# Gate rows by transposes instead of products with the identity, and an exponential issued ahead of attention

## The edit

The eight products of `gate_rows` become eight transposes of the same broadcast column, with the same identity and the same destinations. On ScalarE one exponential of a 128 x 1 column of the identity, into a column of the small statistics tile, is issued before the last values are copied out of PSUM ahead of attention.

```diff
             hi(gu1(10), na_hi)
             act.wait_ge(gu_used, C + gu1(8).n + 1)
             hi(gu1(11), hi_gu[:, 0, :, :])
+            act.activation(st[:, 22:23], ident[:, 0:1], ACT.Exp)
             evac_v(gu1(9), 0)
             act.wait_ge(gu_lo, C + 2 * (GU_L1 + 12))
...
                 for kt in range(KD):
-                    mm = pe.matmul(turn_mix[:, kt // 4, (kt % 4) * P:(kt % 4) * P + P], gcol[:, kt:kt + 1].to_broadcast([P, P]),
-                                   ident[:, :], start=True, stop=True)
+                    mm = pe.transpose(turn_mix[:, kt // 4, (kt % 4) * P:(kt % 4) * P + P], gcol[:, kt:kt + 1].to_broadcast([P, P]),
+                                      ident[:, :])
                 mm.then_inc(g_mm, 1)
```

## What the kernel has to compute

```python
m = silu(cond) @ w_mod + b_mod                   # 6 modulation vectors of 1024 per layer and stream
...
h = h + m[:, 2] * mixer(...)                     # layer 0: conv/pool; layer 1: neighbourhood attention
...
h = h + m[:, 5] * channel_mix(...)               # layer 0: SwiGLU; layer 1: top-2-of-8 SwiGLU experts
...
logits = jnp.concatenate([s_loc, s_ctx], axis=-1)
p = jax.nn.softmax(logits, axis=-1)              # 16 heads
```

## The kernel as it stood

| | us |
|---|---|
| median of 3 runs | 1907.08 (1905.47 to 1907.67) |
| the profiled execution: time / span | 1907.58 / 1905.7 |
| TensorE matmul busy | 1841.8 (97%) |
| VectorE busy | 1329.8 (70%) |
| ScalarE busy | 1038.2 (54%) |
| chain that ended last: share of TensorE | 90% |
| TensorE busy in the gate rows, 96 matmul records | 11.9 |

### Profiler output for the unedited kernel

How to read it: one execution, slowest core, us unless ns; L and a number is a source line. 1 busy time by engine, 2 the same in 40 slices (tenths; PEclk the granted TensorE clock), 3 DMA queues, 4 the chain that set the end, 5 groups by cost and what they waited for, 6 DMA issues and landing times.

```text
span 1905.7 us, 26019 instructions
## 1 busy us (share of the span) xinstructions
PE 1841.8 (97%) x9713; PEld 1482.0 (78%) x9713; DVE 1329.8 (70%) x1263; ACT 1038.2 (54%) x886; POOL 49.2 (3%) x48
## 2 busy tenths in 40 slices
PE   5999999999999999979999999999999999999997
PEld 2678777777788897768877777888888888888886
DVE  4454644355555445668876668889899899888996
ACT  3232424333434345547665547667677676776764
POOL 0000021000000001200000000000000000000000
PEclk8899999999999999989999999999999999999999
DMA  9653498876854354258967779999999899999993
GB/s 325 243 190 110 144 331 300 298 269 228 281 176 154 133 178 132 56 211 316 379 224 266 271 249 354 376 335 381 356 351 371 320 387 357 343 375 339 372 351 147
DMA packets 271962, 523.19 MB, mean 275 GB/s; under 512 B 32258, under 2 KB 78016, under 8 KB 271872
## 3 DMA queue, kind: packets, MB, share of 16 engines
q1 hardware_dynamic: 270656, 517.91, 76.2%
q0 software_dynamic: 1216, 4.02, 0.5%
HBM read 516.83 MB, written 5.04 MB: 274 GB/s over the span
## 4 chain that ended last, share of the span: by engine, by line
PE 90%; DVE 4%; DMA 2%; issue 1%; ACT 1%; SPq 1%; DVEq 1%; POOL 0%; ACTq 0%
PE pg L1659 18%; PE pg L1661 18%; PE pg L1660 18%; PE py L1659 8%; PE py L1660 8%; PE py L1661 8%; PE turn_mix L1646 2%; PE py L1966 2%; PE turn_mix L2029 1%; PE turn_mix L1990 1%; DVE lo_gu L948 1%; DVE scr L983 1%; PE py L2004 1%; DMA raw_gu<-in_w_mod_dram 1%; PE turn_mix L1713 1%
## 5 line engine op out<-in xcount | busy, mean ns | idle before, releaser
L948 DVE TENSOR_TENSOR lo_gu<-raw_gu,hi_gu 128x2048 fp32r<-128x2048 f32 x302 | 681.0, 2289 | 221.3 <-ACT hi_gu L584 220.7
L584 ACT ACTIVATE hi_gu<-raw_gu 128x2048 fp32r<-128x2048 f32 x302 | 564.6, 1908 | 149.2 <-DMA raw_gu<-in_w_ff_up_dram 70.7
L1659 PE MATMUL pg<-hi_gu,a_hi 128*128 128x512 f32 x1256 | 503.8, 401 | 8.7 <-issue 3.8
L1661 PE MATMUL pg<-lo_gu,a_hi 128*128 128x512 f32 x1256 | 491.4, 391 | 0.0
L1660 PE MATMUL pg<-hi_gu,a_lo 128*128 128x512 f32 x1256 | 490.9, 391 | 0.0
L956 DVE TENSOR_TENSOR lo_d<-raw_d,hi_d 128x2048 fp32r<-128x2048 f32 x132 | 301.6, 2285 | 85.2 <-ACT hi_d L599 85.2
L599 ACT ACTIVATE hi_d<-raw_d 128x2048 fp32r<-128x2048 f32 x132 | 252.3, 1912 | 174.8 <-PE py L1661 107.7
L1659 PEld LDWEIGHTS pg<-hi_gu,a_hi 128*128 128x128 f32 x1256 | 236.7, 188 | 74.7 <-issue 25.7
L1661 PEld LDWEIGHTS pg<-lo_gu,a_hi 128*128 128x128 f32 x1256 | 236.3, 188 | 51.5
L1660 PEld LDWEIGHTS pg<-hi_gu,a_lo 128*128 128x128 f32 x1256 | 237.1, 189 | 46.5 <-issue 0.5
L1659 PE MATMUL py<-hi_d,hT 128*128 128x512 f32 x616 | 242.0, 393 | 0.2 <-DVE hT L1208 0.2
(11 more groups left out here) (327 smaller groups left out, 1744.1 us busy)
## 6 DMA issues: line engine op xcount, KB each, us to landing
raw_gu<-in_we_gate_dram SPq DMA_DIRECT2D x224, 512.0 KB, 5.4
raw_gu<-in_we_up_dram SPq DMA_DIRECT2D x224, 512.0 KB, 6.4
raw_d<-in_we_down_dram SPq DMA_DIRECT2D x112, 1024.0 KB, 6.7
raw_gu<-in_w_mod_dram SPq DMA_DIRECT2D x96, 512.0 KB, 5.7
raw_gu<-in_w_ff_gate_dram SPq DMA_DIRECT2D x44, 512.0 KB, 7.6
raw_gu<-in_w_ff_up_dram SPq DMA_DIRECT2D x44, 512.0 KB, 8.4
raw_d<-in_w_ff_down_dram SPq DMA_DIRECT2D x22, 1024.0 KB, 10.3
raw_gu<-in_w_qkv_dram SPq DMA_DIRECT2D x40, 512.0 KB, 4.6
```

Source lines behind the costliest of these rows:

```text
L584: act.activation(dst[:, 4 * h:4 * h + 4, :], raw_gu[:, u.raw_slot, 4 * h:4 * h + 4, :], ACT.Copy).then_inc(gu_hi, 1)
L948: dve.tensor_tensor(lo_[:, k, :], raw_gu[:, u.raw_slot, k, :], hi_[:, k, :].bitcast(F32), ALU.subtract).then_inc(gu_lo, 1)
L1659: pe.matmul(dst, a[0], b[0], start=first, stop=False)
L1661: return pe.matmul(dst, a[0], b[1], start=False, stop=last)
```

## Measured

New time over old: 0.9961, so close to no change.

| | before | after |
|---|---|---|
| median of 7 runs each, us | 1906.87 (1903.22 to 1909.18) | 1900.10 (1898.25 to 1901.17) |
| ratio after / before, 95% interval | | 0.9961 (0.9952 to 0.9970) |
| span of the profiled execution, us | 1905.7 | 1896.8 |

The change makes the kernel 6.8 us faster by the medians, and 5.7 to 9.2 us by the interval of the ratio (0.0030 and 0.0048 of 1906.87).

A forecast was written before the change was run, and what follows sets the result against it. TensorE was taken to bound the kernel where the change acts, busy 97% of the span. Gate rows 5.4 us plus table load 0.9 us make 6.3 us, less about 0.5 us: 1907.1 - 5.8 = 1901.3 us, range 1898.8 to 1905.0 us.

The forecast's parts named there:

- Eight transposes cost half of eight float32 products, by the spacing of records: Gate-row calls: eight transposes cost 0.88 us against 1.78 us for eight products, saving 0.9 us a call, 5.4 us for six.
- Nearly all of it reaches the end, as the stages behind are led by TensorE: Stages behind the six gate-row calls: TensorE leads and weight prefetch follows it, so nearly all 5.4 us reach the end.
- the DMA stream of the experts would take the gain back: Experts: the DMA stream, busy nearly all the time, keeps the time near 1905 us; chance 0.17 for within 0.2%.
- Two of the calls stand just behind a wait for VectorE: Two gate-row calls, behind VectorE's low half of the hidden tile: TensorE's work follows, so their saving should hold.
- The table load, moved into idle time, gives another 0.9 us: Start of attention: the load moves free into ScalarE's 5.79 us of idle time ahead of the last value copy, gaining 0.9 us.
- The load lasts 1.28 us, and only one stands in front of the exponentials: Start of attention: a 1.28 us table load precedes the first exponential; copies between exponentials already run without a load.
- About 0.5 us is lost in later waits: Later waits, no place named: about 0.5 us is taken off the summed saving of 6.3 us.

## Afterwards

### Why the prediction was right, and where it missed

The prediction said 1901.3 us, in a range of 1898.8 to 1905.0 us; 1900.1 us was measured. The main cause of the measured gain is TensorE's time in the six gate-row calls. Each call went from 16 matmul records in 1.78 us to 8 in 0.87 us, 0.91 us less, and six times that is 5.5 us of the 6.8 us between the medians. With the transposes alone, the table load back in its place, the kernel was 4.9 us faster than before (3.1 to 7.1 us). All seven runs of the changed kernel had a granted clock of 0.988 or more. Where the transposes alone had that too, three runs, the median was 1900.5 us, against 1906.9 us in fourteen runs of the kernel before: 6.4 us.

- *Eight transposes cost half of eight float32 products, by the spacing of records.* Right: 0.88 us was forecast and 0.87 us measured. The broadcast column costs a transpose no more than a full tile does (0.87 us for eight, 0.44 us for four of the hidden tile). With the transposes issued twice the kernel was back at the time of before, ratio 1.0007 (0.9998 to 1.0016): it is the number of records that is paid. The Trainium skill says on its page "FP8 and Floating Point Precision" (TensorE Precision Notes) that a true float32 product takes four passes through the array. This case's trace doesn't show passes; it shows two matmul records for each float32 product, 0.11 us apart, and one for each transpose, at the same spacing.
- *Nearly all of it reaches the end, as the stages behind are led by TensorE.* Right, as far as the scatter lets one see. With the products issued twice the kernel took 9.0 us more (6.1 to 11.8 us) for 10.7 us added. In the trace four of the six calls show at their full 1.8 us. Behind the second only 0.3 us showed, where the granted clock differed between the two traces, and behind the last, among the experts, 0.6 us, where six traces differ by 2.5 us anyway. That the DMA stream of the experts would take the gain back was not borne out: with the transposes alone, what follows the last call took 1.0 us less than in the kernel before, the call left out.
- *Two of the calls stand just behind a wait for VectorE.* Misread, without harm: it is one call, the one behind the context feed-forward of layer 0, where the weight load waited 1.9 us and the matmul 1.7 us, 3.6 us in the sum of the row. That call's 1.0 us showed in the trace like the others'.
- *The table load, moved into idle time, gives another 0.9 us.* This is the step that failed. The early exponential alone, with the products kept, gave a ratio of 1.0006 (0.9997 to 1.0015), at best 0.6 us. The load did move for free, and TensorE's wait behind it fell from 1.79 to 0.51 us. But attention goes in steps, two to a head pair, and VectorE must add each pair's bias. That of the third pair was added 14.0 us after attention's first scores in the changed kernel and 14.2 us in the kernel before, though TensorE's scores for it began 2.9 us sooner, and VectorE's wait for it grew from 2.33 to 5.07 us. The fetch of that bias is released by VectorE's second step, which needs no exponential; with the transposes and the late load it was added at 14.05 us too. With the later fetches left out, attention took 55.5 us with the early load and 58.3 us with the late one: 1.28 us of this is the load, seen at TensorE's third scores, and 1.6 us a lower clock. So the load is paid in attention as soon as the fetches no longer hide it, though the whole times of these two kernels don't show it. The miss came from reading TensorE's wait at the start and not the next wait of VectorE, which stands 9 us behind it in the same trace.
- *The load lasts 1.28 us, and only one stands in front of the exponentials.* Right: ScalarE made 11 loads in each of the two traces, one of them for attention. In the kernel before, that one began at 746.90 us and the first exponential at 748.20 us. The Trainium skill's page "ScalarE: Activation LUTs" (What ACT_TABLE_LOAD costs) gives 1283 ns for the load, which the trace matches exactly, and about 1380 ns of drain with it, 2.66 us for a switch. No drain of that size shows here, with 1.30 us from the load's start to the exponential's; for this case the measurement decides.
- *About 0.5 us is lost in later waits.* No row stood behind this term. TensorE's wait for VectorE in front of one transpose of the experts' second job grew from 0.6 to 1.6 us between the two traces. But it was 0.7 to 1.3 us in the traces of the six other kernels, with products and with transposes, so it can't be put down to the change.

That the forecast total came so near was in part luck: it counted 0.9 us for the table, which isn't there, and took 0.5 us off. The 5.5 us of the rows lie 0.2 us below the interval of the measured gain (5.7 to 9.2 us) and 1.3 us below the difference of the medians. What makes up this rest was not shown. The granted clock of a run is a candidate: of 26 runs of the kernel before, those at 0.988 or more had a median of 1906.9 us and the others of 1909.0 us. Nor do the records account for the transposes issued twice, which took 8.9 us more than the changed kernel for 5.3 us of added transposes.

Whether the early load spares attention a fall of the clock stays open: of the four traces with the late load two had the fall there, of the four with the early load none, which is too few to say. Where the bias fetches were in place, such a fall and the load together made VectorE wait for TensorE by 0.28 us ahead of the next fetch. The 8.9 us between the two profiled spans hold 1.6 us that were there before the first changed instruction, and 2.4 us that came in attention with the transfers of the fifth head pair's bias.

### What to carry to other kernels

A float32 product with the identity that only spreads or turns a tile costs two matmul records where a transpose costs one; where TensorE leads, swap them and count 0.11 us for each 128 x 128 record saved. Before a wait at the start of a pipelined stage is priced, follow the stage until each engine has waited once for something else: a fetch that the removed work doesn't release sets the first point at which the gain can vanish. When the term is below 2 us, compare stretches of several traces, since one stage can differ that much between them: attention took 57.8 to 60.4 us here, for reasons other than the change.

### What the runs showed of the hardware

The clock of TensorE falls for a few microseconds in some executions and not in others after the same idle stretch. In the kernel before TensorE was busy 1.30 of 3 us behind the first scores, with a granted clock of 0.85 in them and 0.58 in the next 3 us (the upper level, 1.00, is 2.4 GHz, the lower 1.2 GHz); with the transposes and the late load it was busy 1.23 of 3 us at the same place and the clock stayed at 1.00 there and behind. Eight transposes that take 1.09 us at the upper level took 1.97 us in the fall. By the starts of TensorE's next scores a fall cost it 1.6 us.

The eight small transfers of the third head pair's bias landed between 2.28 and 3.60 us after the last of them was issued, in kernels that issue the same transfers in the same order, the first of them 4.7 us behind the first scores, with the DMA engines busy for about half of the time. That moved the moment at which the bias was added from 14.0 to 15.3 us. It was 2.5 us or less in the three traces with the late load and 2.35, 3.43 and 3.60 us in the three with the early one. Whether the early load has a part in it is not shown.
